# Two forget-row buffers, key splits signalled by head, and another order in the forgetting pairs

### Which function is being tuned?

```python
h = rms_norm(x, g_mix)
proj = h @ w_in                       # q, k, v of both branches, forget logits, two gates
# stick-breaking branch
z = q @ k.T * scale
log_fail = where(strict, log_sigmoid(-z), 0)
w = where(strict, exp(log_sigmoid(z) + reverse_cumsum(log_fail) - log_fail), 0)
y_sb = (w @ v) @ w_o_sb
# forgetting branch: q and k are RMS-normalised per head
c = cumsum(log_sigmoid(f_logit + b_forget))
z = q @ k.T * scale + c[t] - c[s]     # c[s]: the forget row of the head
y_fx = (softmax(where(causal, z, -inf)) @ v) @ w_o_fox
x = x + (sigmoid(g_A) * y_sb + sigmoid(g_B) * y_fx) @ w_out
u = causal_depthwise_conv(rms_norm(x, g_ffn) @ w_up) + conv_b
x = x + (silu(u_gate) * u_val) @ w_down
```

### What does the change do?

Four things. A second buffer for the forget row: one of the six raw tiles is left out of the weights' rotation from the first forgetting value tile to gate 14, and rows alternate between it and `cum`, each with its own semaphore; a row is loaded two heads ahead. The key splits signal per head and half instead of per half of a pair, and a score waits for its own head and half. The halo score of a stick-breaking pair is issued one pair later, and GpSimd splits those key weights before it copies the halo queries. In the forgetting pairs TensorE, VectorE and ScalarE take another order.

```diff
--- before.py
+++ after.py
@@ -119,13 +119,19 @@
 
 
 LATE_ITEM = [ITEM_OF_W[WIDX["out", RAWS]], ITEM_OF_W[WIDX["up", 0, 0]] + RAWS + 1]
+LOAN_ITEM, LOAN_END = ITEM_OF_W[WIDX["v", FX, 0]], ITEM_OF_W[WIDX["gate", 14]]
 RAW, _free = [], list(range(RAWS))
 for _i in range(len(ITEMS)):
+    if _i == LOAN_ITEM:
+        LOAN = _free.pop(0)
+    if _i == LOAN_END:
+        _free.insert(0, LOAN)
     if _i in LATE_ITEM:
         _free.insert(0, RAWS + LATE_ITEM.index(_i))
     RAW.append(_free.pop(0))
     _free.append(RAW[-1])
 RAW_PREV = [max([j for j in range(i) if RAW[j] == RAW[i]], default=None) for i in range(len(ITEMS))]
+LOAN_PREV = max(j for j in range(LOAN_ITEM) if RAW[j] == LOAN)
 RAW_FILLS = [sum(RAW[j] == RAW[i] for j in range(i + 1)) for i in range(len(ITEMS))]
 
 
@@ -216,6 +222,7 @@
         sq2 = [norm[:, T * j:T * j + T] for j in range(1, 4)]
         cum_halo = stage_t[0:2 * H, 0:S]
         act_t = v_t[:, 0:FT * 2 * P].rearrange("p (f s t) -> p f s t", f=FT, s=2)
+        cum_buf = [raw[LOAN], cum]
         raw += [o_t[:, 0:W], cum_t[:, 0:W]]
         x_own = prob_t[:, 0:KT * T].rearrange("p (k t) -> p k t", k=KT)
         x2 = prob_t[:, KT * T:2 * KT * T].rearrange("p (k t) -> p k t", k=KT)
@@ -250,8 +257,9 @@
         v_done, v_high, v_low = sem("v_done"), sem("v_high"), sem("v_low")
         own_scaled, q_scaled, q_high, q_low = (sem(n) for n in ("own_scaled", "q_scaled", "q_high", "q_low"))
         q_sq, q_norm, q_ln, q_inv, q_normed = (sem(n) for n in ("q_sq", "q_norm", "q_ln", "q_inv", "q_normed"))
-        f_crossed, f_summed, f_scaled, f_act, f_dve, cum_stored, cum_in, cum_halo_in = (sem(n) for n in (
-            "f_crossed", "f_summed", "f_scaled", "f_act", "f_dve", "cum_stored", "cum_in", "cum_halo_in"))
+        f_crossed, f_summed, f_scaled, f_act, f_dve, cum_stored, cum_halo_in = (sem(n) for n in (
+            "f_crossed", "f_summed", "f_scaled", "f_act", "f_dve", "cum_stored", "cum_halo_in"))
+        cum_in = [sem("cum_in0"), sem("cum_in1")]
         k_half, k_staged, k_sq, k_norm, k_ln, k_inv, k_normed, k_high, k_low = (sem(n) for n in (
             "k_half", "k_staged", "k_sq", "k_norm", "k_ln", "k_inv", "k_normed", "k_high", "k_low"))
         scored, halo_scored, score_free = sem("scored"), sem("halo_scored"), sem("score_free")
@@ -320,6 +328,11 @@
             u = unit_index(a)
             return 2 * (u // 2 % 2) + u % 2
 
+        def k_split_at(a, c):
+
+            u = unit_index(a)
+            return 4 * (u // 2) + 2 * c + u % 2 + 1
+
         def rows_of(a):
 
             lo, hi = slice(0, HD), slice(HD, P)
@@ -342,6 +355,9 @@
                 elif i >= RAWS:
 
                     sp.wait_ge(w_used, WIDX["out", 0] if RAW[i] == RAWS else WIDX["up", 0, 0])
+                if i == LOAN_END:
+
+                    sp.wait_ge(score_free, SB_HALO + H)
                 kind, n = ITEMS[i]
                 sp.dma_start(raw[RAW[i]], xt[n] if kind == "x" else wall[n]).then_inc(raw_in[RAW[i]], 16)
             sp.dma_start(cols[:], cols_in).then_inc(cols_sem, 16)
@@ -390,10 +406,12 @@
             for i, (kind, w) in enumerate(ITEMS):
                 if splitter(i) == "pool":
                     hi, lo = parts(w)
-                    if ORDER[w][0] == "k" and ORDER[w][1] != PAIRS:
+                    if ORDER[w][0] == "k" and ORDER[w][1] > PAIRS:
                         halo_queries(ORDER[w][1] - 1)
                     pool.wait_ge(w_high, HIGH_COUNT[i])
                     pool.tensor_tensor(lo, raw[RAW[i]], hi.bitcast(F32), ALU.subtract).then_inc(low_g, 1)
+                    if ORDER[w][0] == "k" and ORDER[w][1] < PAIRS:
+                        halo_queries(ORDER[w][1] - 1)
                     if ORDER[w] in (("k", PAIRS - 1), ("k", 2 * PAIRS - 1)):
                         halo_queries(ORDER[w][1])
 
@@ -470,8 +488,6 @@
             def score(a):
                 u, br = unit_index(a), branch_of(a)
 
-                pe.wait_ge(k_high, u - u % 2 + 2)
-                pe.wait_ge(k_low, u - u % 2 + 2)
                 group = 3 if br == FX else 2 if u == 2 * PAIRS - 2 or u == 2 * PAIRS - 1 else 1
                 pe.wait_ge(q_high, group)
                 pe.wait_ge(q_low, group)
@@ -483,6 +499,8 @@
                 o = sc[a % 2]
                 m, e = u % H // 2, u % 2
                 for c in range(2):
+                    pe.wait_ge(k_high, k_split_at(a, c))
+                    pe.wait_ge(k_low, k_split_at(a, c))
                     keys_c = kk[:, k_slot(a), HALF * c:HALF * c + HALF]
                     pe.matmul(o[:, HALF * c:HALF * c + HALF], qhl[:, m, e, 0, HALO:T], keys_c, start=True, stop=False)
                     pe.matmul(o[:, HALF * c:HALF * c + HALF], qhl[:, m, e, 1, HALO:T], keys_c, start=False, stop=c == 0)
@@ -672,8 +690,9 @@
                 for n, u in enumerate(heads_of(p)):
                     score(u)
                     if p and not n:
+                        score_halo(p - 1)
                         values(b)
-                score_halo(p)
+            score_halo(PAIRS - 1)
 
 
             a, b = heads_of(PAIRS - 1)
@@ -721,13 +740,14 @@
                     pe.wait_ge(g_scaled, g)
                 keys(p, 1, range(4))
                 keys_norm(p, 0)
+                keys(p, 1, range(4, 6))
                 values(a)
-                keys(p, 1, range(4, KT))
+                keys(p, 1, range(6, KT))
                 turn(b)
                 gate(g)
                 keys_norm(p, 1)
+                gate(g + 1)
                 values(b)
-                gate(g + 1)
                 gate(g + 2)
                 score_pair(p)
 
@@ -928,8 +948,7 @@
                     act.wait_ge(halo_scored, p - 1)
                 for a in heads_of(p):
                     r = rows_of(a)[0]
-                    o = act.activation(kk[r, k_slot(a), HALF * c:HALF * c + HALF], stage[c][r, :], ACT.Copy)
-                o.then_inc(k_high, 1)
+                    act.activation(kk[r, k_slot(a), HALF * c:HALF * c + HALF], stage[c][r, :], ACT.Copy).then_inc(k_high, 1)
 
             def k_square(p, c):
                 n = 2 * (p - PAIRS) + c
@@ -976,11 +995,16 @@
                 act.wait_ge(cum_stored, 16)
                 if x < H:
 
-                    act.wait_ge(score_free, SB_HALO + 1 + x)
-                    act.dma_start(cum, cum_dram[x:x + 1, :].to_broadcast([P, S])).then_inc(cum_in, 16)
+                    if x:
+                        act.wait_ge(score_free, SB_HALO + x)
+                    elif splitter(LOAN_PREV):
+                        act.wait_ge(*low_done(LOAN_PREV))
+                    else:
+                        act.wait_ge(w_used, ITEMS[LOAN_PREV][1] + 1)
+                    act.dma_start(cum_buf[x % 2], cum_dram[x:x + 1, :].to_broadcast([P, S])).then_inc(cum_in[x % 2], 16)
                 else:
 
-                    act.wait_ge(k_low, 4 * PAIRS)
+                    act.wait_ge(k_low, 8 * PAIRS)
                     for k in range(HALO):
                         act.dma_start(cum_halo[H * k:H * k + H, :], cum_dram[:, :]).then_inc(cum_halo_in, 16)
 
@@ -990,8 +1014,8 @@
                 act.wait_ge(score_free, a + 1)
                 act.activation(prob(a)[rows, :], prob(a)[rows, :], ACT.Exp, scale=-1.0, bias=row_max[rows, x:x + 1],
                                accum_out=den[rows, x:x + 1]).then_inc(fx_exp, 1)
-                if x + 1 < H:
-                    load_cum(x + 1)
+                if x + 2 < H:
+                    load_cum(x + 2)
 
             def turn_out(a):
                 for f in range(2):
@@ -1123,6 +1147,7 @@
             k_inverse(PAIRS, 0)
             q_out(2)
             load_cum(0)
+            load_cum(1)
             k_out(PAIRS, 0)
             k_square(PAIRS, 1)
             halo_copy(SB)
@@ -1159,9 +1184,9 @@
             a, b = heads_of(2 * PAIRS - 1)
             load_cum(H)
             fx_weights(a)
+            fx_weights(b)
+            turn_out(a)
             halo_lows(FX)
-            turn_out(a)
-            fx_weights(b)
             half_sum(a)
             turn_out(b)
             fx_weights(FX_HALO)
@@ -1305,12 +1330,12 @@
 
             def k_out(p, c):
 
-                dve.wait_ge(k_high, 2 * p + c + 1)
                 for a in heads_of(p):
                     own, other = rows_of(a)
                     half = slice(HALF * c, HALF * c + HALF)
-                    d = dve.tensor_tensor(kk[other, k_slot(a), half], stage[c][own, :], kk[own, k_slot(a), half].bitcast(F32), ALU.subtract)
-                d.then_inc(k_low, 1)
+                    dve.wait_ge(k_high, k_split_at(a, c))
+                    dve.tensor_tensor(kk[other, k_slot(a), half], stage[c][own, :], kk[own, k_slot(a), half].bitcast(F32),
+                                      ALU.subtract).then_inc(k_low, 1)
 
             def sb_sum(a):
 
@@ -1337,8 +1362,8 @@
                     bias = cum_halo
                 else:
                     dve.wait_ge(scored, unit_index(a) + 1)
```

(35 more changed lines are left out.)

### What did one profiled run look like?

The page is one execution under the profiler, slowest core; times in us unless marked ns, Lnnn a source line. Parts: engine busy times, 40 slices in busy tenths (PEclk is TensorE's granted clock), DMA queues, the critical chain, the costliest instruction groups (busy, mean ns, idle before and its releaser), DMA issues.

```text
span 476.6 us, 7647 instructions; the slowest of 8 cores (469.2 to 476.6 us)
## 1 busy us (share of the span) xinstructions
PE 459.3 (96%) x2998; PEld 403.8 (85%) x2998; DVE 278.1 (58%) x500; ACT 241.3 (51%) x410; POOL 33.1 (7%) x34
## 2 busy tenths in 40 slices
PE   7999999999999999999999999989899999999995
PEld 6788778878888897999887868888899999999993
DVE  2591345898797977341454646553323676667674
ACT  4781246688778958241444535435034454444452
POOL 1000001120220520020020200000000000000000
PEclk9999999999999999999999999989999999999998
DMA  7872011260202121121053442832899999999961
GB/s 211 261 254 107 1 52 38 64 238 11 88 1 88 53 81 46 45 89 44 1 163 103 133 133 82 212 108 92 263 341 336 306 336 316 297 333 299 329 248 44
DMA packets 21763, 74.45 MB, mean 156 GB/s; under 512 B 2352, under 2 KB 3776, under 8 KB 21728
## 3 DMA queue, kind: packets, MB, share of 16 engines
q1 hardware_dynamic: 20400, 69.45, 44.2%
q10 hardware_dynamic: 1328, 4.52, 3.4%
HBM read 73.40 MB, written 0.56 MB: 155 GB/s over the span
## 4 chain that ended last, share of the span: by engine, by line
PE 66%; DVE 17%; DMA 9%; ACT 4%; issue 2%; SPq 1%; ACTq 0%; DVEq 0%
PE scores L410 13%; PE project L410 12%; PE turn_and_values L828 5%; DMA cum<-neg_cum_forget 4%; DVE prob L1322 3%; PE project L449 3%; PE project L448 3%; PE project L447 3%; PE project L415 3%; PE project L417 3%; PE project L416 3%; PE turn_and_values L535 3%; DMA raw<-in_wall 2%; DVE prob_turned L1358 2%; DVE prob L1328 2%
## 5 line engine op out<-in xcount | busy, mean ns | idle before, releaser
L447 PE MATMUL project<-x_split,ring_h 128*128 128x512 f32 x112 | 44.5, 397 | 0.0
L449 PE MATMUL project<-x_split,ring_l 128*128 128x512 f32 x112 | 43.9, 392 | 0.0
L448 PE MATMUL project<-x_split,ring_h 128*128 128x512 f32 x112 | 43.8, 391 | 0.0
L410 PE MATMUL project<-own_x_scaled,raw 128*128 128x130 f32 x336 | 41.8, 282 | 0.0
L410 PEld LDWEIGHTS project<-own_x_scaled,raw 128*128 128x128 f32 x336 | 40.8, 197 | 0.4
L410 PEld LDWEIGHTS scores<-token_scale,raw 128*128 128x128 f32 x336 | 39.2, 190 | 0.7
L410 PE MATMUL scores<-token_scale,raw 128*128 128x130 f32 x336 | 39.7, 274 | 0.0
L396 POOL TENSOR_TENSOR ring_l<-raw,ring_h 128x1024 fp32r<-128x1024 f32 x10 | 28.2, 2828 | 127.3 <-ACT ring_h L880 127.3
L1209 ACT ACTIVATE prob<-stage,cols 128x128 f32<-128x128 f32 x44 | 19.3, 486 | 29.3 <-DVE stage L1612 29.3
L415 PE MATMUL project<-ring_h,x_split 128*128 128x256 f32 (+1 forms) x112 | 33.5, 299 | 0.1
L417 PE MATMUL project<-ring_h,x_split 128*128 128x256 f32 (+1 forms) x112 | 33.0, 294 | 0.0
(11 more groups left out here) (252 smaller groups left out, 1030.2 us busy)
## 6 DMA issues: line engine op xcount, KB each, us to landing
raw<-in_wall SPq DMA_DIRECT2D x105, 512.0 KB, 5.8
attn_out<-in_wall SPq DMA_DIRECT2D x9, 512.0 KB, 6.2
raw<-in_xt SPq DMA_DIRECT2D x8, 512.0 KB, 6.7
cum<-neg_cum_forget ACTq DMA_DIRECT2D x8, 512.0 KB, 4.4
cum<-in_wall SPq DMA_DIRECT2D x8, 512.0 KB, 5.5
prob<-in_xt SPq DMA_DIRECT2D x1, 520.0 KB, 9.3
out<-attn_out ACTq DMA_DIRECT2D x1, 256.0 KB, 2.1
out<-attn_out SPq DMA_DIRECT2D x1, 256.0 KB, 2.0
```

What stands on the lines that cost most here:

```text
L410: mm = pe.matmul(o[:, 0:T], raw[RAW[i]][:, kt * P:(kt + 1) * P], moving[:, kt, :], start=kt == first, stop=kt == last)
L447: pe.matmul(pjb[c], hi[:, kt, :], xh, start=kt == 0, stop=False)
L448: pe.matmul(pjb[c], hi[:, kt, :], xl, start=False, stop=False)
L449: mm = pe.matmul(pjb[c], lo[:, kt, :], xh, start=False, stop=kt == KT - 1)
```

### How fast was the old version?

| | |
|---|---|
| time, median of 3 runs | 478.98 us (478.2 to 482.24) |
| profiled execution, its own time | 478.4 us |
| its span, slowest core (core 1) | 476.6 us |
| spans of the 8 cores | 469.2 to 476.6 us |
| TensorE (PE) busy | 459.3 us, 96% |
| VectorE (DVE) busy | 278.1 us, 58% |
| ScalarE (ACT) busy | 241.3 us, 51% |
| GpSimd (POOL) busy | 33.1 us, 7% |
| moved by DMA | 74.45 MB, mean 156 GB/s |

### What did the forecast say?

The prediction took TensorE, busy 459.3 of 476.6 us, as the bound. It summed 2.7 + 1.0 + 0.4 + 0.4 = 4.5 us, less 0.7, to 3.8 us: 478.98 to about 475.2 us, range 472.2 to 478.6.

### What happened to the run time?

New time over old: 0.9916, so faster.

The changed kernel takes 475.67 us (median), the kernel before 479.22 us in the same comparison. The ratio is 0.9916, with an interval of 0.9893 to 0.9939: 0.84% of 479.22 us, or 4.0 us faster (2.9 to 5.1). The profiled execution spans 472.2 us on its slowest core, core 7, and 468.4 to 472.2 us over the eight.

What follows compares the result with a forecast made beforehand.

Steps and rivals of the forecast that it cites:

- TensorE bounds the kernel and only its own waits count: Whole kernel: TensorE is busy 459.3 of 476.6 us, so only waits TensorE itself has can be given back.
- The last pair was to give 2.7 us: Last forgetting pair: with two row buffers, 2.7 of 3.0 us of TensorE's waits were expected back.
- the 0.8 and 2.0 us waits before the two heads' values: Last forgetting pair: TensorE waits 0.79 us for the first head's values, 1.98 us for the second's, blamed on the late row.
- the halo sums as newly put ahead of these low parts, at 0.3 us: Last pair, VectorE: halo sums, now ahead of the second head's low parts, keep 0.3 us of the gain.
- 1.0 us from the waits for norms in the pairs before the last: Pairs before the last: TensorE waits 1.1 us for norms as ScalarE and VectorE come late from the row; 1.0 returns.
- Key signals were put at 0.4 us: Before the scores: key splits by head should give about half of TensorE's 1.0 us wait, 0.4 us.
- The 0.7 us taken off for a tighter weight stream: Branch and output weights: reaching them earlier, with five tiles while one is lent, may cause weight waits; 0.7 us deducted.
- other waits for values: Pairs other than the last: of 1.8 us that TensorE waits for values, perhaps 0.4 us returns.

### Why the time came out as predicted, and where the sum was wrong

The kernel became 4.0 us faster (475.67 us, ratio 0.9916, interval 0.9893 to 0.9939), and 475.2 us was forecast. **The main cause is what was gained ahead of gate 9, the first gate product of the last forgetting pair, and not in that pair:** the second forget-row buffer, and the key signals together with the later halo scores. Each alone made the kernel before faster by about as much as the whole change: with the buffer 476.09 against 480.83 us, and 2.4 us less from the first key product of the stick-breaking pairs to gate 9; with the key signals, halo scores and GpSimd's order 476.47 against 480.83 us, and 2.5 us less. All of these together, without the new orders, took 472.76 against 479.16 us, and 5.9 us less to gate 9 (229.40 to 223.55). The new orders give 1.7 us of that back, and the full change keeps 4.1 us.

- **That TensorE bounds the kernel and only its own waits count held.** The gains show as shorter stretches of TensorE's timeline: up to the first product of the branch projections they add up to 4.3 us for the full change (4.1 and 0.2; 4.0 measured, 2.9 to 5.1), 8.0 without the new orders (8.1 measured, 5.1 to 11.2), 3.8 for the buffer alone (4.7 measured, 2.9 to 6.5) and 2.5 for the key signals, halo scores and GpSimd's order (4.0 measured, 2.5 to 5.5). A trace shows one execution, so the fit cannot be closer.
- **The last pair was to give 2.7 us; it gave none. This is the step that failed.** The forecast put the 0.8 and 2.0 us waits before the two heads' values down to the late forget row. For the first head this was right: with the second row alone its wait, 0.79 to 1.15 us on three of the eight cores before, was gone on all. For the second head it was wrong: the row was read in time, and a wait of 2.12 us stayed, because VectorE made the second head's low parts behind the halo sums, mask and bias pass. The forecast took the halo sums as newly put ahead of these low parts, at 0.3 us; they stood ahead of them in the kernel before as well. The new order does remove the waits, but the stretch from gate 9 to the turn of the halo rows' weights takes 17.68 us on the best core, against 17.33. Gate 14 now waits 2.8 us: ScalarE copies the second head's value halves behind the halo rows' exponential and a table load of 1.28 us, as it did before, but VectorE now sums these halves ahead of scaling gate 12, whose bank gate 14 needs. Moving the copy ahead brought 14.71 us and 469.61 us in all. The forecast counted a wait removed, and did not follow the reordered queues one product further.
- **The middle pairs were undersized.** The forecast had 1.0 us from the waits for norms in the pairs before the last. With the row alone the two middle pairs (from the second forgetting pair's halo scores to the last pair's) fell from 26.71 and 26.77 to 25.71 and 25.70 us, 2.1 us together. With the full change they took 25.92 and 25.94 us, 1.6 us together; a gate ahead of the second head's values makes ScalarE wait 1.68 us before it splits the next keys. The reading that the row held back the norms was right.
- **Key signals were put at 0.4 us, and the later halo scores were not priced.** Signals alone brought 0.8 us to gate 9, almost none of it in the stick-breaking pairs (78.96 to 78.86 us). With the halo scores between a score and the values behind it, these pairs fell to 77.56 us. The forecast looked at the wait that shortened, not at the one behind it that grew to 1.29 us.
- **The orders were taken as free or helpful.** TensorE's alone made the kernel before 0.5% slower. All of them cost the changed kernel 25.9 instead of 25.1 us for each middle pair, and 25.5 instead of 23.5 us from gate 9 to the first branch product (medians of the cores).
- **The 0.7 us taken off for a tighter weight stream is not settled.** From the first branch product to the end the changed kernel took 147.8 us and the kernel before 146.8 (medians of the cores in one execution each), so a loss of about this size is there. Of TensorE's waits in it, those for weights went from 0.6 to 0.9 us, and those for VectorE's low parts near the end from 1.3 to 2.0 us. So the weights are the smaller part, and why VectorE is later stays open; no run took the lent tile or the earlier arrival apart. With the row alone, the stretch from the stick-breaking pairs to the second forgetting pair stayed at 95.6 us, so five tiles held it as well as six.

So the total was near by luck: the 2.7 us of the last pair did not come, and ahead of gate 9 came 4.1 us where the forecast's other terms make 1.8 (1.0 for the norms, 0.4 for other waits for values, 0.4 for the key signals).

### What carries over to other kernels?

A wait that names an engine can be a wait for its queue and not for its data: before a late transfer is blamed, list what the engine did between the transfer's landing and the instruction that released the wait. Here the profile of the kernel before already showed the halo sums, mask and bias pass in that place. When orders are changed, follow every queue through the next two or three products, above all past a table load or a rarely run side task such as the halo rows. And measure a buffer and an order apart: here the buffer, the signals and the halo scores brought 5.9 us ahead of the last pair, and the orders shipped with them took 1.7 back there and 2.0 from gate 9 to the first branch product.

### What did the hardware show beyond the forecast?

The wait in the last pair costs more than its length on the cores where TensorE's clock falls with it. Windows of TensorE in the changed kernel, core 7 (stretch, length, busy, granted clock, DMA share, GB/s):

```profile
308.00:312.00 4.00, 1.92 (x18) 1.00 0.70 210
312.00:316.00 4.00, 3.27 (x23) 0.75 0.14 56
316.00:320.00 4.00, 4.00 (x21) 0.50 0.38 131
320.00:324.00 4.00, 4.00 (x17) 0.89 0.36 131
```

and in the changed kernel with the value halves copied first, core 7:

```profile
308.00:312.00 4.00, 4.00 (x38) 1.00 0.65 197
312.00:316.00 4.00, 4.00 (x23) 1.00 0.73 231
```

In the first, TensorE was busy 1.92 of 4 us, and then its clock was granted at 0.50 for the four us from 316 on, the lower of its two levels (1.2 instead of 2.4 GHz). The Trainium skill, in "TensorE: Matmul & The Clock Gate", section "What's actually happening", gives idleness as the reason for the lower level; the trace agrees, by these rows. In the stretch behind the last pair the clock fell on five of eight cores in the profiled execution before the change and on five after it. With the copy moved ahead, and no wait there, it fell on none. The length of the wait alone did not decide it: the 2.8 us wait stood on all eight cores of the changed kernel, and a wait of 2.12 us before the last pair's second values, on all eight as well, was followed by the lower clock on four with the second row alone, and on one in the changed kernel without its orders. From gate 9 to the first branch product the changed kernel takes 23.9 us at full clock and 27.0 us on core 7; without the wait all eight cores take 20.9 us. A wait of 2.8 us was worth 3.0 us at full clock, and 6.1 us on core 7, the slowest.

The table load on ScalarE, core 7, took 1.28 us, from 309.90, 0.1 us behind the end of the exponential, and the copy behind it started at 311.19, as soon as the load was over. The Trainium skill, in "ScalarE: Activation LUTs", section "What ACT_TABLE_LOAD costs", states about 1.28 us for the load, and a drain that brings a switch to 2.66 us. The trace agrees on the load; no such drain stands ahead of it or behind it here, and the measurement decides.
